# A fourth raw weight buffer in the work area, sliding heads in pairs, and a joined opening

**Profile.** How to read it: one execution, slowest core, us unless ns; L and a number is a source line. 1 busy time by engine, 2 the same in 40 slices (tenths; PEclk the granted TensorE clock), 3 DMA queues, 4 the chain that set the end, 5 groups by cost and what they waited for, 6 DMA issues and landing times.

```text
span 1647.3 us, 21179 instructions
## 1 busy us (share of the span) xinstructions
PE 1600.8 (97%) x8930; PEld 1380.9 (84%) x8930; DVE 1085.1 (66%) x1154; ACT 777.6 (47%) x944; POOL 51.4 (3%) x119
## 2 busy tenths in 40 slices
PE   7999999899999999999999999999999999999998
PEld 6888889788888888878888887888888787888886
DVE  5666656566665766668676664677666767876666
ACT  5434435564445544457644344435444445454442
POOL 1000000100000000010000001000000011000000
PEclk9999999999999999999999999999999998999999
DMA  7655544455554655432476554447555542475551
GB/s 266 224 188 188 170 141 129 129 176 193 184 200 141 215 193 183 165 114 78 141 230 197 187 162 133 154 153 256 191 188 202 172 167 78 133 238 190 193 192 45
DMA packets 187852, 283.37 MB, mean 172 GB/s; under 512 B 5687, under 2 KB 142510, under 8 KB 187630
## 3 DMA queue, kind: packets, MB, share of 16 engines
q1 hardware_dynamic: 184702, 271.29, 49.8%
q0 software_dynamic: 3056, 10.72, 1.9%
HBM read 280.46 MB, written 1.05 MB: 171 GB/s over the span
## 4 chain that ended last, share of the span: by engine, by line
PE 88%; DVE 7%; ACT 3%; issue 1%; DMA 1%; SPq 0%; DVEq 0%; ACTq 0%
PE wk L679 23%; PE acc L616 15%; PE acc L617 14%; PE acc L618 14%; PE wk L682 12%; DVE weights_low L1675 2%; PE wk L616 2%; PE wk L618 2%; PE wk L617 2%; ACT weights_high L1306 1%; DMA weights_raw<-ffn_w_in_dram 1%; PE wk L641 1%; DVE x_rows L2156 1%; PE wk L998 0%; DVE hidden L1908 0%
## 5 line engine op out<-in xcount | busy, mean ns | idle before, releaser
L1675 DVE TENSOR_TENSOR weights_low<-weights_raw,weights_high 128x2048 fp32r<-128x2048 f32 (+2 forms) x185 | 419.1, 2269 | 185.0 <-ACT weights_high L1306 184.3
L1306 ACT ACTIVATE weights_high<-weights_raw 128x2048 fp32r<-128x2048 f32 (+2 forms) x185 | 351.5, 1902 | 352.2 <-PE wk L682 220.5
L679 PE MATMUL wk<-turned_halves,weights_high 128*128 128x512 f32 x1632 | 407.6, 392 | 0.0
L679 PEld LDWEIGHTS wk<-turned_halves,weights_high 128*128 128x128 f32 x1632 | 297.2, 188 | 55.8
L616 PE MATMUL acc<-weights_high,hidden_high 128*128 128x512 f32 x640 | 251.2, 393 | 0.7 <-DVE hidden_low L1867 0.7
L617 PE MATMUL acc<-weights_low,hidden_high 128*128 128x512 f32 x640 | 250.5, 391 | 0.0
L618 PE MATMUL acc<-weights_high,hidden_low 128*128 128x512 f32 x640 | 249.5, 390 | 0.0
L682 PEld LDWEIGHTS wk<-turned_halves,weights_low 128*128 128x128 f32 x1632 | 222.6, 190 | 15.9
L682 PE MATMUL wk<-turned_halves,weights_low 128*128 128x256 f32 x1632 | 227.5, 282 | 0.0
L1675 DVE TENSOR_TENSOR weights_low<-work,weights_high 128x2048 fp32r<-128x2048 f32 x73 | 167.2, 2291 | 63.9 <-ACT weights_high L1306 62.3
L1306 ACT ACTIVATE weights_high<-work 128x2048 fp32r<-128x2048 f32 x73 | 140.3, 1922 | 142.9 <-PE wk L682 103.5
(11 more groups left out here) (315 smaller groups left out, 1608.1 us busy)
## 6 DMA issues: line engine op xcount, KB each, us to landing
weights_raw<-ffn_w_in_dram SPq DMA_DIRECT2D x76, 1024.0 KB, 5.1
work<-ffn_w_out_dram SPq DMA_DIRECT2D x29, 1024.0 KB, 4.8
weights_raw<-mlp_w_up_dram SPq DMA_DIRECT2D x22, 1024.0 KB, 5.3
weights_raw<-mlp_w_down_dram SPq DMA_DIRECT2D x22, 1024.0 KB, 4.9
weights_raw<-ffn_w_out_dram SPq DMA_DIRECT2D x15, 1024.0 KB, 4.9
work<-ffn_w_in_dram SPq DMA_DIRECT2D x12, 1024.0 KB, 5.1
weights_raw<-a_w_in_dram SPq DMA_DIRECT2D x12, 1024.0 KB, 5.2
work<-mlp_w_up_dram SPq DMA_DIRECT2D x10, 1024.0 KB, 5.3
```

The source lines that it names most:

```text
L679: nc.tensor.matmul(both.rearrange("p (c s) -> p c s", c=2), wh[:, k, c], xT[:, :, k, :], start=k == 0, stop=False, skip_group_check=True)
L1306: A(part(whi, u), part(raw, u), ACT.Copy).then_inc(high_ready, 1)
L1675: V.tensor_tensor(part(wlo, u), part(raw, u), part(whi, u).bitcast(F32), ALU.subtract).then_inc(unit_ready, 1)
```

**Old kernel.**

- time, median of 3 runs: 1648.65 us (1644.21 to 1661.05)
- the profiled execution: 1649.04 us, span 1647.3 us
- TensorE matmul busy: 1600.8 us (97%)
- VectorE busy: 1085.1 us (66%)
- ScalarE busy: 777.6 us (47%)
- GpSimd busy: 51.4 us (3%)
- granted TensorE clock: 0.995
- DMA: 283.37 MB, mean 172 GB/s
- chain that ended last: PE 88%, DVE 7%, ACT 3%

**Computes.**

```python
def first_block(x, ...):               # two layers
    for i in range(2):
        x = x + w * rms_norm(swiglu(rms_norm(x, g[0]), ...), g[1])
        m = stick_breaking_attention(h, ...) if i == 0 else multi_head_latent_attention(h, ...)
        x = x + rms_norm(m, g[3])
        x = x + w * rms_norm(swiglu(rms_norm(x, g[4]), ...), g[5])
...
def second_block(x, ...):              # one mLSTM layer, one sliding-window layer
    mix = mlstm_mixer(x, ...)          # i == 0
    mix = swa_sink_attention(x, ...)   # i == 1: 16 query heads of 64, 4 key heads, window 128
    x = layer_norm(alpha * x + mix, ...)
    x = layer_norm(alpha * x + square(relu(x @ w_up)) @ w_down, ...)
    x = x + sigmoid(x @ w_gate + b_gate) * (p[i] @ w_proj)
```

**Modification.**

- A second spare raw buffer at `work[8192:10240]`, out of use in the stick-breaking, latent, mLSTM and sliding stages; the first spare is now also out of use in the stick-breaking stage.
- Sliding attention: queries and keys of two heads are turned by one 128-wide transpose, the scores of two heads go to two halves of the rows of TensorE, and raised scores have four slots instead of three. The scores' buffer is freed once the vector engine has read it, not once the maximum is known.
- Stick-breaking: the sums over later keys take two fp32r halves of the softplus against rounded masks instead of f32; the mask on the diagonal is added by a matmul in the scores, instead of a multiply on VectorE and a select on GpSimd.
- Second row tiles of RMS-normed stages are scaled on VectorE and then transposed.
- Opening: gains come by ScalarE's queue and positions by GpSimd's; the first unit lands and is split in two halves; the angles are made later. Seven products of the identity run first on TensorE.
- Latent: the whole rope is on VectorE. End: the last row tile is multiplied, added and stored in two halves. Some splits stand earlier or later in the order.

```diff
-        spare = work[:, 10240:10240 + UNIT]
+        spares = [work[:, 10240:10240 + UNIT], work[:, 8192:8192 + UNIT]]
+        SPARE_USED = [("sb", "mla", "mlstm"), ("sb", "mla", "mlstm", "swa")]
...
+            first = slot(raw, 0, 8)
+            sp.dma_start(x[:, 0, :], x_d[:, 0, :]).then_inc(x_loaded[0], 16)
+            sp.dma_start(first[:, 0:4, :], ffn_in[0][0][0][:, 0:4, :]).then_inc(first_landed, 16)
+            sp.dma_start(first[:, 4:8, :], ffn_in[0][0][0][:, 4:8, :]).then_inc(landed[0], 16)
+            sp.dma_start(x[:, 1, :], x_d[:, 1, :]).then_inc(x_loaded[1], 16)
...
-                    rows = src[:, t, k * P:(k + 1) * P]
-                    if scaled:
-                        mm = nc.tensor.matmul(dst, rows, scales[:, t, :], start=True, stop=True)
+                    rows = (xn if scaled and t else src)[:, t, k * P:(k + 1) * P]
+                    if scaled and t == 0:
+                        mm = nc.tensor.matmul(dst, rows, scales[:, :], start=True, stop=True)
                     else:
                         mm = nc.tensor.transpose(dst, rows, ident[:, :])
...
+                    for z, q, k in heads:
+                        nc.tensor.matmul(diagonal(z[:, 0:QB]), sb_masks[:, 2, :],
+                                         sb_masks[:, 3, :].unsqueeze(1).broadcast_to([P, 2, P]), start=False, stop=False,
                                          skip_group_check=True).then_inc(sbs["z_ready"], 1)
...
-                    nc.tensor.matmul(z[:, 0:S], neg_tri[:, :], sp[:, 0:S], start=False, stop=False, skip_group_check=True)
-                    nc.tensor.matmul(z[:, P:S], neg_ones[:, :], sp[:, S:QB], start=False, stop=False, skip_group_check=True)
-                    nc.tensor.matmul(z[:, S:QB], neg_tri[:, :], sp[:, S:QB], start=False, stop=True,
-                                     skip_group_check=True).then_inc(sbs["logits_ready"], 1)
+                    for half in (sb_high, sb_low):
+                        sp = half[:, h % 4, :]
+                        nc.tensor.matmul(z[:, P:S], sb_masks[:, 1, :], sp[:, S:QB], start=False, stop=False,
+                                         skip_group_check=True)
+                        mm = nc.tensor.matmul(z[:, 0:QB], sb_masks[:, 0, :], sp, start=False, stop=half is sb_low,
+                                              skip_group_check=True)
...
+                def scores(p):
+                    if p:
+                        pe.wait_ge(swa_s["scores_read"], 2 * p)
...
+                    heads = [(wk[:, e, :], swa_qT[HD * e:HD * e + HD, p, :], swa_kT[HD * e:HD * e + HD, p // 4, :])
+                             for e in range(2)]
+                    for s, q, kk in heads:
+                        nc.tensor.matmul(s[:, 0:P], q[:, 0:P], kk[:, 0:P], start=True, stop=True, skip_group_check=True)
+                    for s, q, kk in heads:
+                        nc.tensor.matmul(s[:, P:QB], q[:, P:S], kk, start=True, stop=True,
+                                         skip_group_check=True).then_inc(swa_s["scores_ready"], 1)
...
-                V.tensor_scalar(scales[:, t, :], ident[:, :], y, None, ALU.mult).then_inc(scales_ready, 1)
+                if t == 0:
+                    ins = V.tensor_scalar(scales[:, :], ident[:, :], y, None, ALU.mult)
+                else:
+                    ins = V.tensor_scalar(xn[:, t, :], x[:, t, :], y, None, ALU.mult)
...
-                    V.tensor_tensor(diagonal(e), diagonal(e), later[:, :].unsqueeze(1).broadcast_to([P, 2, P]),
-                                    ALU.mult).then_inc(sbs["softplus_ready"], 1)
+                    high = sb_high[:, h % 4, :]
+                    chain.link(V.tensor_copy(high, e))
+                    V.tensor_tensor(sb_low[:, h % 4, :], e, high.bitcast(F32), ALU.subtract).then_inc(sbs["softplus_ready"], 1)
...
+                if U == TOTAL:
+                    dve.wait_ge(ple_s["gate"], T * n + 2)
+                    for c, done in enumerate((half_ready, x_ready)):
+                        q = slice(c * BANK, (c + 1) * BANK)
...
+                        chain.link(V.tensor_tensor(xn[:, 1, q], xn[:, 1, q], acc[:, 0, q], ALU.mult))
+                        V.tensor_tensor(x[:, 1, q], x[:, 1, q], xn[:, 1, q], ALU.add).then_inc(done, 1)
+                    return
```

More of the change, by code:

```diff
@@ L114, in build @@
         ident = sb("identity", [P, P])
-        scales = sb("rms_scales", [P, T, P])
+        scales = sb("rms_scales", [P, P])
         eps = sb("eps", [P, 3])
         stat = sb("stat", [P, 64])
+        with nc.sbuf_tensor("work_front", [P, 9216], F32), nc.sbuf_tensor("softplus_halves", [P, 2, 4, QB], F32R) as halves, \
+                nc.sbuf_tensor("exact_masks", [P, 4, P], F32R) as sb_masks:
+            sb_high, sb_low = halves[:, 0], halves[:, 1]
         work = sb("work", [P, 13312])
@@ L140, in build @@
         wk = ctx.enter_context(nc.psum_tensor("wk", [P, 4, BANK], F32))
-        landed = [sem(f"unit_landed_{s}") for s in range(RAW + 1)]
+        landed = [sem(f"unit_landed_{s}") for s in range(RAW + 2)]
         high_ready = sem("unit_high_ready")
+        first_landed = sem("first_half_landed")
+        first_high = sem("first_half_high")
+        first_low = sem("first_half_low")
         unit_ready = sem("unit_ready")
@@ L238, in build @@
         raw_at, raw_turn, raw_before = [], [], []
-        held = [[] for _ in range(RAW + 1)]
+        held = [[] for _ in range(RAW + 2)]
         for u in range(TOTAL):
-            free = [s for s in range(RAW + 1) if s < RAW or spare_free(u)]
-            s = min(free, key=lambda s: held[s][-1] if held[s] else s - RAW - 1)
+            free = [s for s in range(RAW + 2) if s < RAW or spare_free(s - RAW, u)]
+            s = min(free, key=lambda s: held[s][-1] if held[s] else s - RAW - 2)
             raw_before.append(held[s][-1] if held[s] else None)
@@ L249, in ring @@
             if tensor is raw:
-                return raw[:, raw_at[u], :] if raw_at[u] < RAW else spare
+                return raw[:, raw_at[u], :] if raw_at[u] < RAW else spares[raw_at[u] - RAW]
             return tensor[:, u % RING, :]
@@ L299, in build, with head, raised @@
         swa_kv = work[:, 2048:3072].rearrange("p (t n) -> p t n", t=T)
-        swa_qT = work[0:HD, 3072:7168].rearrange("p (h s) -> p h s", s=S)
-        swa_kT = work[0:HD, 7168:8192].rearrange("p (h s) -> p h s", s=S)
+        swa_qT = work[:, 3072:5120].rearrange("p (j s) -> p j s", s=S)
+        swa_kT = work[:, 7168:7680].rearrange("p (a s) -> p a s", s=S)
+        swa_pairs = swa_q.rearrange("p t (j e) w -> p t j (e w)", e=2)
+        hid_flat = hid.rearrange("p b n -> p (b n)")
+        def head(name, n):
+            return 8 * (n // 8) + 4 * (n % 2) + n % 8 // 2 if name == "swa" else n
+        def raised(name, h):
+            return hid_flat[:, (h % 4) * QB:(h % 4 + 1) * QB] if name == "swa" else hid[:, h % 3, 0:QB]
         ml_q = work[:, 0:1024].rearrange("p (h s) -> p h s", s=S)
@@ L490, in _ @@
                     mlp(U, n)
[L491 to L494, removed]
+            last = T * (len(STAGES) - 1)
+            sp.wait_ge(x_ready, last + 1)
+            sp.dma_start(out_d[:, 0, :], x[:, 0, :]).then_inc(out_stored, 16)
+            sp.wait_ge(half_ready, 1)
+            sp.dma_start(out_d[:, 1, 0:BANK], x[:, 1, 0:BANK]).then_inc(out_stored, 16)
+            sp.wait_ge(x_ready, last + 2)
+            sp.dma_start(out_d[:, 1, BANK:D], x[:, 1, BANK:D]).then_inc(out_stored, 16)
+            sp.wait_ge(out_stored, 48)
         @block.gpsimd
@@ L500, in _ @@
                 nc.gpsimd.memset(eps[:, j:j + 1], value).then_inc(eps_ready, 1)
+            for t in range(2):
+                pool.dma_start(pos_i[2 * t:2 * t + 2, :], a[("positions", "positions_2")[t]].rearrange(
+                    "b (t p) -> (b t) p", p=P)).then_inc(pos_loaded, 16)
             nc.gpsimd.memset(ident[:, :], 0.0).then_inc(pool_chain, 1)
@@ L581, in vectors @@
                     sent[0] += 1
[L583 to L590, removed]
             order = Chain(pool, pool_order)
@@ L696, in group_rows @@
                 for k in range(KD):
+                    if u == 0 and t == 0 and k == 4:
+                        wait_unit(0)
                     wait_turned(k, t)
@@ L963, in sb_stage, with attention @@
                         mm.then_inc(result, 1)
-            def attention(name, sm, qT, kT, v, between):
+            def attention(name, sm, scores, between, turn_late=None):
                 late = name == "swa"
[L970 to L991, removed]
                 def turn_probs(h):
@@ L1017, in attention @@
                 scores(0)
-                scores(1)
+                if not late:
+                    scores(1)
                 between()
                 for h in range(HEADS):
-                    if h + 2 < HEADS:
+                    if late and h % 2 == 0 and h + 2 < HEADS:
+                        scores(h // 2 + 1)
+                    if not late and h + 2 < HEADS:
```

(121 more changed lines are left out.)

171 lines of the change are left out of this document (89 added, 82 removed).

**Estimate beforehand.** TensorE, busy 97% of the span, was taken to bound the kernel. Gains of 1 + 7 + 3 + 7 + 5 + 3 + 1 = 27 us, less 3 for new waits, gave 1625 us, range 1611 to 1639.

**After the run.** Change in run time: -0.32%.

Over 20 runs each the changed kernel took 1641.59 us median (1638.79 to 1643.46), the kernel before 1645.82 us. The ratio is 0.9968, with a 95% interval of 0.9956 to 0.998: about 5 us faster, where the forecast of 1625 us asked for 24 and its range ended at 1639. The profiled execution took 1638.79 us.

A forecast was written before the change was run, and what follows sets the result against it.

The forecast's parts named there:

- seven gains: Whole kernel: buffer 1, sliding scores 7, paired turns 3, stick-breaking sums 7, scaled rows 5, opening 3, closing 1 us.
- new waits: No place in the kernel named: 3 us taken off the 27 us sum of gains.
- a group's busy time is work: Sliding scores priced from (8.0 + 6.3)/12 = 1.19 us a head, stick-breaking sums from 10.4 + 6.2 + 6.1 = 22.7 us.
- sliding scores: Sliding stage: a head's 1.19 us compared with 0.55 in stick-breaking, 10 us over 16 heads, about 3 given back by VectorE.
- sums over later keys: Stick-breaking logits' tails: 22.7 us as f32 become 12 to 14 with halves and mask product; 9 us less, 2 lost.
- turns: Sliding stage: turning heads in pairs halves 40 transposes, worth about 3 us.
- Scaled rows: Turning scaled rows: 48 matmuls of second tiles become one-record transposes, worth 6 us, less 1 for the wider scaling.
- The opening: Start of kernel: the opening ends at 14.40 us; half-unit splits begin it about 3 us earlier.
- The buffer: Fourth raw buffer: can win 3 us at most outside attention, given 1 us.
- The end: End of kernel: closing adds and stores in halves win 1 us.

**Why the prediction was wrong.**

The forecast was seven gains summing to 27 us, less 3 for new waits, which gives 1625 us; the kernel took 1641.59 us, about 5 us less than before.

**The main cause.** TensorE bounds the kernel and the direction was right, but the work taken out of its order was about a third of what was forecast: at full clock the stages add up to 8.4 us less. Of that, about 3.5 us came back, because TensorE was granted half its clock for longer: mean clock 0.9952 in the changed kernel's runs, 0.9973 in those of the kernel before, with its two longest left out. The sliding stage's part alone is worth as much as the whole: put alone into the kernel before it gave 1641.31 us, the whole change 1641.59. The other parts took out some 4 us more at full clock, and the clock took that back.

**The rule "a group's busy time is work" failed.** The step of the forecast that failed is the price of its two largest terms, the sliding scores and the sums over later keys: both were sums of busy times of groups. A matmul record holds its time in the pipe, which overlaps the next matmul; where small groups alternate, that overlap counts twice. Start to start is what leaves TensorE's order. A head's sums in the kernel before, and in the changed one (start us, us, line):

```profile
266.67 0.70 PE L906 MATMUL wk<-work,minus_lower 128*128 128x256 f32 x2
267.21 0.38 PE L907 MATMUL wk<-work,minus_ones 128*128 128x128 f32 x2
267.43 0.39 PE L908 MATMUL wk<-work,minus_lower 128*128 128x128 f32 x2
267.65 0.60 PE L906 MATMUL wk<-work,minus_lower 128*128 128x256 f32 x2
```

```profile
265.81 0.51 PE L915 MATMUL wk<-exact_masks 128*128 128x256 f32 x2
266.15 0.22 PE L925 MATMUL wk<-softplus_halves,exact_masks 128*128 128x128 f32 x1
266.21 0.39 PE L927 MATMUL wk<-softplus_halves,exact_masks 128*128 128x384 f32 x1
266.44 0.22 PE L925 MATMUL wk<-softplus_halves,exact_masks 128*128 128x128 f32 x1
266.50 0.39 PE L927 MATMUL wk<-softplus_halves,exact_masks 128*128 128x384 f32 x1
266.73 0.22 PE L925 MATMUL wk<-softplus_halves,exact_masks 128*128 128x128 f32 x1
```

One head took 0.98 us (267.65 - 266.67), where the groups' busy time gave 22.7/16 = 1.42. It now takes 0.58, and the mask product costs a pair 0.34: 16 x 0.40 - 8 x 0.34 = 3.7 us of work. The forecast was 22.7 less 12 to 14, so 9, with 2 of it lost to the longer vector chain. With waits the stage gained 2.5 us at full clock, and with f32 sums put back it was 3.5 us longer.

**Sliding scores.** The forecast took 1.19 us a head, from busy times in a window from 1370 to 1402 us, and 10 us in all, less 3 on VectorE. The window from 1365 to 1402 us before, cut in three, shows a second fault:

```profile
1365.00:1374.00 9.00, 8.66 (x53) 6.38 (x51) 8.07 (x18) 4.71 (x18) 5.95 (x13) 1.00 0.04 3
1374.00:1385.00 11.00, 10.72 (x44) 8.22 (x45) 5.31 (x15) 5.87 (x20) 0.65 (x2) 0.53 0.51 191
1385.00:1402.00 17.00, 16.43 (x112) 12.90 (x111) 15.14 (x40) 10.56 (x39) 0.00 (x0) 1.00 0.21 63
```

A third of what the forecast read (10.2 of 32 us) ran at half clock, so its durations were no prices. At full clock, one head before and one pair after:

```profile
1386.64 0.48 PE L990 MATMUL wk<-work 64*128 64x128 f32 x2
1386.96 0.59 PE L991 MATMUL wk<-work 64*128 64x256 f32 x2
1387.49 0.55 PE L998 MATMUL wk<-identity,hidden 128*128 128x128 f32 x3
```

```profile
1379.49 0.49 PE L1253 MATMUL wk<-work 64*128 64x128 f32 x4
1379.81 0.60 PE L1255 MATMUL wk<-work 64*128 64x256 f32 x4
1380.42 0.55 PE L995 MATMUL wk<-identity,hidden 128*128 128x128 f32 x3
```

0.85 us a head became 0.93 a pair, about 6 us in all, and 20 turns fewer at 0.13 us each give some 2.6 us. The mechanism was right, also that the softmax chain would take some back: TensorE's waits for the exponentials in this stage rose from 0.9 to 4.1 us. Net 4.1 us where 10 were forecast for scores and turns.

**Scaled rows.** Six us less one were forecast from 25.8 us for 192 records. Each turn did get about 0.9 us shorter, but TensorE then waited for the halves of the turned rows: 9.1 us in 13 waits, against 4.7 us in 6 with the matmul put back. Each of three feed-forward stages gained 0.2 us, and lost it again with the matmul put back.

**The opening.** The first product did start 4.7 us earlier (9.73 us against 14.40), but the second unit's low half is ready only at 16.5 us, and the first two tiles' work is done before that:

```profile
16.52 0.39 PE L625 MATMUL acc<-weights_high,turned_halves 128*128 128x256 f32 x1 [2.61 <-DVE weights_low L1727]
...
17.82 0.32 PE L626 MATMUL acc<-weights_low,turned_halves 128*128 128x256 f32 x1
17.93 0.41 PE L627 MATMUL acc<-weights_high,turned_halves 128*128 128x256 f32 x1
18.15 0.41 PE L625 MATMUL acc<-weights_high,turned_halves 128*128 128x256 f32 x1
18.36 0.41 PE L626 MATMUL acc<-weights_low,turned_halves 128*128 128x256 f32 x1
```

TensorE idles 2.61 us and then falls to half clock at 17.9 us, which the steps of 0.11 us growing to 0.21 show. The seven early products do bring full clock forward: it sets in at about 7.7 us with them and at 13.2 us in the changed kernel without them. But the second unit's first product started only 0.15 us later without them. At full clock 2.1 of the forecast 3 us remain; as measured, the changed kernel's stage ended 0 to 0.8 us earlier than in the two traces before.

**Small terms.** The buffer was given 1 us and is worth 0: with it unused every stage it serves kept its length within 0.1 us. The end gave 0.6 us of 1. New waits were put at 3 us with no place; the one stage that got longer, the latent one, cost 1.7 us, of which about 1 us is waits behind the rope, now whole on VectorE, and 0.2 us the wider scaling; the rest was not traced to a row.

**The clock was not in the forecast at all.** It was a term of the size of the result. In the changed kernel's stick-breaking stage TensorE stood idle for 3.4 of the 15 us from 296 us, in waits for the softplus halves (1.27 and 0.61 us) among others, and then it had half its clock for 6.8 us:

```profile
311.46:318.29 6.83, 5.57 (x24) 3.71 (x21) 3.63 (x5) 2.88 (x4) 0.00 (x0) 0.50 0.47 154
```

The pattern repeats: 6.8 us of half clock in this stage in the traces of all four kernels with the softplus in halves, and 3.4, 3.4, 3.4 and 0 us in the four traces with f32 sums. With f32 sums put back into the changed kernel its time was the same, 1641.06 us. The Trainium skill ("TensorE: Matmul & The Clock Gate", What's actually happening) says that a monitor of TensorE's recent activity sets its clock, with two levels. The traces show the two levels; how far activity explains the falls they leave open, as the 10.2 us in the sliding stage before came after 9 us in which TensorE was busy for 8.66.

What stays open: why the clock falls in some executions and not in others of the same kernel. In the sliding stage before it fell for 10.2 us once and for 3.4 us once, and the opening's fall appears in two of four traces of kernels with the same opening. Nor does the clock account for all of the spread: runs of the kernel before took 1642 us at a mean clock of 0.999 and 1647 us at 0.998, where the clock explains 1.6 us. Kernels that differ only in how long TensorE waits at such a place, at equal work, were not run.

**What to carry to other kernels.**

Price a matmul by the distance between starts inside one repeat of its loop, in a stretch at full clock, and never by a group's busy time. When TensorE is the bound, ask of each microsecond taken out what TensorE waits for next; in stages that already have waits, the clock may take back what the shorter work gave. Compare stage by stage, and read the granted clock of each run before crediting a stage with its difference.

**What the runs showed of the hardware.**

- The same kernel's runs form steps: the kernel before took about 1642 us at a mean granted clock of 0.999, 1644 us at 0.999 or 0.997, and 1647 to 1649 us at 0.998 to 0.994. Differences of 2 to 5 us between kernels are of the size of these steps.
- With seven 128x128 products ahead of the real work TensorE's first eight turns by matmul took 2.25 us, without them 3.78.
- A VectorE subtraction of two operands over 2048 columns took 2.29 us alone. Beside GpSimd's products it took 2.35 us once, with the product at work on GpSimd drawn out from 0.74 to 2.81 us, and 4.76 us once.
- The f32 score matmuls of a pair of 64-row heads on the two halves of TensorE's rows took 0.93 us; those of one head alone took 0.85 us.
- Eight transposes of 128x128 in f32 leave 8 records and took 1.03 to 1.09 us, eight f32 matmuls of the same size 16 records and 1.95 to 2.05 us.
